# Heads, read-outs and gate blocks interleaved on TensorE, and the last squares of a projection taken block by block

## What was changed

The order of TensorE's list changes at six places, VectorE's at one, and the tail of a projection is split in two.

- NSA heads: the turns and the read-out of the head before stand inside the q product (after 9 and 14 of its 16 matmuls); the scores stand after 2 matmuls of the gate product, not 4. The last head of a group is finished inside the next group's first product, and for the last group between the first runs of the output projection.
- Last pair of layer 1: seven of eight matmuls of GLU blocks 0 and 1 stand before and after the last read-out.
- Projections with a `late` part: the first run of the second pair of blocks is begun before the wait. The first projection now has such a part.
- `unscaled`: the sum for the norm stands after 5 matmuls, not 9.
- VectorE, layer 1: `angles` of the next pair comes after `states(3)`.
- Forget mask: the cumulated gate of head 0 is fetched by a DMA of its own, and its mask is made outside the loop.
- Tail of a projection: the last two blocks of x are added, squared and summed one at a time.

```diff
@@ unscaled
-                    if between is not None and k == 8:
+                    if between is not None and k == 4:
                         between()
@@ block_products(..., late=None, banks_free=(), between=None, begun=0)
+                if late is None:
+                    run(first, lambda j: weights(f, q, 0, j), lambda j: mix[:, lo[j], early], True, begun)
...
+                if between is not None:
+                    between[0]()
                 for sem, value in banks_free:
                     pe.wait_ge(sem, value)
...
                 run(second, form(0), lambda j: sums[1][:, j], True, 0, upto)
+                if between is not None:
+                    between[1]()
                 pe.wait_ge(later_read, after(5 * g - 5))
                 run(third, form(1), lambda j: sums[0][:, j], True, 0, upto)
                 if late is not None:
+                    for n in f.pairs[1]:
+                        if n in (f.pairs[1][0], f.pairs[1][2]) and n is not None:
+                            wait_load(pe, ph, i, n)
+                    for j in range(upto):
+                        pe.matmul(bank[3][:, 0:P], weights(f, 1, 0, j), mix[:, lo[j], early], start=j == 0,
+                                  stop=j == kh - 1)
                     pe.wait_ge(late[1], late[2])
@@ pair (layer 1)
                 if not last:
                     pe.wait_ge(za_used, after(i + 1))
                     product(even1, i + 1, 0, bank[0])
+                    read_two(2)
+                    return
+                pe.wait_ge(za_used, after(PAIRS))
+                pe.wait_ge(y_mixed, after(PAIRS - 1))
+                wait_load(pe, glu, 0, 0)
+                glu_block(0, 0, 7)
                 read_two(2)
+                pe.wait_ge(zb_used, after(PAIRS))
+                glu_block(1, 0, 7)
+
+            def glu_block(b, k0, k1):
+                for k in range(k0, k1):
+                    mm = pe.matmul(bank[b % 2][:, 0:T], tile(glu, b // 2, 8 * (b % 2) + k), mix[:, 16 + k, :],
+                                   start=k == 0, stop=k == 7)
+                if k1 == 8:
+                    mm.then_inc(used, 1)
...
-            pe.wait_ge(y_mixed, after(PAIRS - 1))
-            pe.wait_ge(za_used, after(PAIRS))
-            pe.wait_ge(zb_used, after(PAIRS))
+            pe.wait_ge(y_mixed, after(PAIRS))
...
+                glu_block(b, 7 if b < 2 else 0, 8)
             pe.wait_ge(o_used, after(PAIRS))
             pe.wait_ge(glu_t, after(7))
-            out_proj(fast1, 4, 0, range(8), range(8, 16), sums1, 8, None, ((glu_mixed, after(8)),))
+            out_proj(fast1, 4, 0, range(8), range(8, 16), sums1, 8, (4, glu_mixed, after(8), 4),
+                     ((glu_t, after(8)),))
@@ group (nsa)
-                    product(nsa, i, 4 + 2 * e, bank[0])
                     if e:
+                        product(nsa, i, 4 + 2 * e, bank[0], 0, 9)
                         finish(e - 1, 0)
+                        product(nsa, i, 4 + 2 * e, bank[0], 9, 14)
+                        finish(e - 1, 1)
+                        product(nsa, i, 4 + 2 * e, bank[0], 14, KT)
+                    else:
+                        product(nsa, i, 4, bank[0])
...
-                    product(nsa, i, 5 + 2 * e, bank[1], 0, 4)
-                    if e:
-                        finish(e - 1, 1)
+                    product(nsa, i, 5 + 2 * e, bank[1], 0, 2)
...
-                    product(nsa, i, 5 + 2 * e, bank[1], 4, KT)
-                finish(HPG - 1, 0)
+                    product(nsa, i, 5 + 2 * e, bank[1], 2, KT)
                 if not last:
                     pe.wait_ge(q_ready, after(q_base + 4 * i + 4))
-                    product(nsa, i + 1, 0, bank[0])
-                finish(HPG - 1, 1)
+                    product(nsa, i + 1, 0, bank[0], 0, 9)
+                    finish(HPG - 1, 0)
+                    product(nsa, i + 1, 0, bank[0], 9, KT)
+                    finish(HPG - 1, 1)
+                    return
+                block_products(fast3, 0, 0, range(8), range(8, 16), sums3a, 20, None,
+                               ((z_used, after(g_base + HEADS)), (m_ready, after(s_base + HEADS))),
+                               (lambda: finish(HPG - 1, 0), lambda: finish(HPG - 1, 1)))
+                block_products(fast3, 0, 1, range(8), range(8, 16), sums3a, 20, None,
+                               ((o_used, after(o_base + HEADS)),))
@@ GpSimd: the forget mask
-            for first, last in ((0, 4), (4, HEADS)):
+            for first, last, landed_in in ((0, 1, cum_first), (1, HEADS, cum_in)):
...
-            g.wait_ge(cum_in, 32)
-            with g.Fori(0, HEADS) as i:
+            g.wait_ge(cum_first, 16)
+            forget_mask(0)
+            g.wait_ge(cum_in, 16)
+            with g.Fori(1, HEADS) as i:
@@ VectorE: layer 1
                 states(2)
-                angles(i + 1, i + 1)
+                states(3)
                 v.wait_ge(zb_tanh, after(i + 1))
...
-                states(3)
                 v.wait_ge(za_used, after(i + 1))
...
+                angles(i + 1, i + 1)
@@ VectorE: combine, for the last pair of blocks before a norm (ScalarE squares each block likewise)
+                if final:
...
+                    xb = x[:, ds(4 * block + 2 * q, 1), :]
+                    v.tensor_tensor(xb, xb, block_pair[:, 0:1, :], ALU.add).then_inc(tail_added, 1)
+                    st.mark(add_squares(0))
+                    v.wait_ge(used, done(f.ph, i, 7 * q + 7))
+                    v.tensor_tensor(block_pair[:, 1, 0:P], third, part_b, ALU.add).then_inc(later_read, 1)
+                    v.wait_ge(later_read, after(5 * g + 5))
+                    xb = x[:, ds(4 * block + 2 * q + 1, 1), :]
+                    v.tensor_tensor(xb, xb, block_pair[:, 1:2, :], ALU.add).then_inc(x_added, 1)
...
+                    add_squares(1).then_inc(ssq_ready, 1)
+                    return
```

More of the change, by code:

```diff
@@ L337, in program @@
         raw_ready, first_scaled = signal("raw_ready"), signal("first_scaled")
+        tail_added, tail_squared = signal("tail_added"), signal("tail_squared")
         g_made = signal("g_made")
@@ L370, in program @@
         cum_made = signal("cum_made")
-        cum_out, cum_in = (ctx.enter_context(nc.semaphore(n)) for n in ("cum_out", "cum_in"))
+        cum_out, cum_first, cum_in = (ctx.enter_context(nc.semaphore(n)) for n in (
+            "cum_out", "cum_first", "cum_in"))
         z_tanh, z_used = signal("z_tanh"), signal("z_used")
@@ L540, in norm_of_squares, with block_products @@
                 mm.then_inc(sum_ready, 1)
-            def block_products(f, i, q, lo, hi, sums, sums_needed, late=None, banks_free=()):
+            def block_products(f, i, q, lo, hi, sums, sums_needed, late=None, banks_free=(), between=None,
+                               begun=0):
                 ph, kh = f.ph, f.kh
@@ L563, in block_products @@
                 pe.wait_ge(first_read, after(2 * g - 2))
+                if late is None:
+                    run(first, lambda j: weights(f, q, 0, j), lambda j: mix[:, lo[j], early], True, begun)
                 upto = kh if late is None else late[0]
-                run(first, lambda j: weights(f, q, 0, j), lambda j: mix[:, lo[j], early], True, 0, upto)
+                if late is not None:
+                    run(first, lambda j: weights(f, q, 0, j), lambda j: mix[:, lo[j], early], True, 0, upto)
+                if between is not None:
+                    between[0]()
                 for sem, value in banks_free:
@@ L597, in out_proj @@
                         block_products(f, first, q, lo, hi, sums, sums_needed, None if q else late,
-                                       () if q else banks_free)
+                                       () if q else banks_free, None, late[0] if q else 0)
                 with pe.Fori(start, turns) as i:
@@ L889, in _ @@
             group(GROUPS - 1, True)
-            out_proj(fast3, 4, 0, range(8), range(8, 16), sums3a, 20, None, ((o_used, after(o_base + HEADS)),))
+            out_proj(fast3, 3, 1, range(8), range(8, 16), sums3a, 20)
             out_proj(fast3, 4, 4, range(16, 24), range(24, 32), sums3b, 24)
@@ L952, in keep_raw, with block_reads, columns_of, one @@
                 s.activation(dst, block, ACT.Copy, scale=g).then_inc(raw_ready, 1)
-            def block_reads(f, turns, first, squares, g=None, x_raw=None, scaled=None):
-                with s.Fori(0, turns) as n:
+            def block_reads(f, turns, first, tail=None, g=None, x_raw=None, scaled=None):
+                def columns_of(n, q, c):
+                    return ds(4 * n + 2 * q + c, 1)
+                def one(tile3, k):
+                    return tile3[:, k, :].rearrange("p a t -> p (a t)")
+                def raw_blocks(n, q, only):
+                    if g is not None:
+                        for c in only:
+                            k = columns_of(n, q, c)
+                            keep_raw(one(x, k), g[:, k], one(x_raw, k))
```

(109 more changed lines are left out.)

## The program it belongs to

```python
# layer 1: attention with a relative bias (16 heads) beside an S5 state-space part with a GLU
x = x + concat(attention * silu(za), glu(gelu(s5(u))) * silu(zb)) @ w_out_even
# layer 2: attention with a forget gate (16 heads)
x = x + (forget_attention * silu(z)) @ w_out_odd;  x = rms_norm(x)
# layer 3: hgrn2 (16 heads) beside native sparse attention (nsa: 4 groups of 4 heads)
y = concat(hgrn2(...) * silu(a_g), nsa(...) * silu(b_g)) @ even_w_out
# layer 4: causal convolution and RG-LRU in 10 blocks
x = rms_norm(x + y ...);  hr = rglru(xb);  x = x + (hr * silu(g)) @ odd_w_out
return rms_norm(x)
```

## The kernel as it stood

| | before |
|---|---|
| time, median of 3 runs | 2839.15 us (2837.15 to 2839.62) |
| time of the profiled execution | 2838.43 us |
| its span | 2836.6 us |
| TensorE busy (PE) | 2774.4 us, 98% |
| VectorE, ScalarE, GpSimd busy | 1165.2, 588.4, 216.9 us |
| mean granted TensorE clock | 0.993 |
| TensorE's wait at the last norm's sum (L516, for ssq) | 3.1 us |
| TensorE's wait in the first projection for the sums of the last gate blocks (L552, for L1324) | 1.4 us |
| TensorE's wait in the last projection for the last RG-LRU block (L552, for L1870) | 0.8 us |

### One profiled run, no edit

One profiled execution on the slowest core, in us unless ns is written; L12 is line 12 of the kernel. 1 busy time (PEld: TensorE's weight loads), 2 busy tenths in 40 slices (PEclk: granted clock), 3 DMA queues, 4 the chain that ended last, 5 costly groups with the idle time before them and its releaser, 6 DMA issues.

```text
span 2836.6 us, 45606 instructions
## 1 busy us (share of the span) xinstructions
PE 2774.4 (98%) x17268; PEld 2513.1 (89%) x17268; DVE 1165.2 (41%) x2796; ACT 588.4 (21%) x1317; POOL 216.9 (8%) x451
## 2 busy tenths in 40 slices
PE   8999999999999999999999999999999999999997
PEld 6888878989999999899999989888888999888897
DVE  6666665510100036544445441111113564444555
ACT  3221211211111112333333320111111012222201
POOL 0011110000000000222222210000000000000000
PEclk9999999999999999999999999999999999999998
DMA  6334432444444345333333326333332544444432
GB/s 233 138 132 142 138 114 104 180 148 148 137 144 148 133 148 180 117 132 118 133 132 122 131 104 230 122 131 117 119 119 74 177 160 160 165 152 148 162 149 104
DMA packets 63349, 400.43 MB, mean 141 GB/s; under 512 B 6704, under 2 KB 13376, under 8 KB 16960
## 3 DMA queue, kind: packets, MB, share of 16 engines
q1 hardware_dynamic: 62976, 397.58, 39.9%
q0 software_dynamic: 320, 2.11, 0.2%
HBM read 397.56 MB, written 2.11 MB: 141 GB/s over the span
## 4 chain that ended last, share of the span: by engine, by line
PE 90%; issue 5%; DVE 2%; ACT 1%; DMA 1%; POOL 1%; POOLq 0%; DVEq 0%; ACTq 0%; SPq 0%
PE psum L500 49%; PE psum L552 18%; PE psum L509 12%; PE psum L748 2%; PE psum L910 1%; PE psum L606 1%; PE psum L707 1%; PE psum L850 1%; PE psum L639 1%; PE psum L613 1%; PE psum L629 1%; PE psum L529 1%; PE psum L812 1%; POOL w L1191 0%; PE psum L848 0%
## 5 line engine op out<-in xcount | busy, mean ns | idle before, releaser
L500 PE MATMUL psum<-h,ring 128*128 128x256 f32 x7072 | 1572.4, 380 | 5.4 <-DVE h L1302 5.4
L500 PEld LDWEIGHTS psum<-h,ring 128*128 128x128 f32 x7072 | 1328.5, 190 | 192.1 <-issue 19.3
L509 PEld LDWEIGHTS psum<-ring,h 128*128 128x128 f32 x3072 | 350.3, 192 | 2.5 <-issue 0.2
L509 PE MATMUL psum<-ring,h 128*128 128x128 f32 x3072 | 350.9, 275 | 0.0
L552 PE MATMUL psum<-mix,ring 128*128 128x128 f32 x1792 | 214.5, 276 | 0.0
L552 PEld LDWEIGHTS psum<-mix,ring 128*128 128x128 f32 x1792 | 208.2, 193 | 0.1
L1430 DVE CUSTOM_DVE_ANT_0 score<-psum,near 128x128 f32<-128x128 f32 x96 | 29.2, 354 | 313.4 <-PE psum L606 293.1
L552 PE MATMUL psum<-h,ring 128*128 128x128 f32 x1024 | 119.9, 275 | 1.7 <-DVE h L1324 1.4
L552 PEld LDWEIGHTS psum<-h,ring 128*128 128x128 f32 x1024 | 117.0, 192 | 2.1 <-issue 1.6
L1724 DVE COPY_PREDICATED small<-con,psum 128x256 f32<-128x256 uint32 x128 | 56.8, 444 | 82.4 <-PE psum L751 54.2
L1808 DVE SCALAR_TENSOR_TENSOR mix<-psum,gz 128x256 f32 (+1 forms) x16 | 6.8, 424 | 165.1 <-PE psum L851 165.1
(11 more groups left out here) (383 smaller groups left out, 2760.7 us busy)
## 6 DMA issues: line engine op xcount, KB each, us to landing
ring<-w_out SPq DMA_DIRECT2D x80, 1024.0 KB, 5.3
ring<-w_odd SPq DMA_DIRECT2D x64, 1024.0 KB, 4.9
ring<-w_hgrn SPq DMA_DIRECT2D x64, 1024.0 KB, 4.9
ring<-w_even SPq DMA_DIRECT2D x48, 1024.0 KB, 4.9
ring<-w_nsa SPq DMA_DIRECT2D x48, 1024.0 KB, 4.9
ring<-w_rg SPq DMA_DIRECT2D x40, 1024.0 KB, 4.9
ring<-w_cmp_in SPq DMA_DIRECT2D x8, 1024.0 KB, 4.9
ring<-w_rgg SPq DMA_DIRECT2D x10, 512.0 KB, 5.6
```

Of the source, the lines that this page charges most:

```text
L500: mm = pe.matmul(dst[:, 0:T], tile(ph, n, k), h[:, k, :], start=k == 0, stop=k == KT - 1)
L509: mm = pe.matmul(dst[:, tt * P:(tt + 1) * P], h[:, k, tt * P:(tt + 1) * P], tile(ph, n, k), start=k == 0, stop=k == KT - 1)
```

## Timing with the edit

Faster: a run takes 1.3% less time than it did.

The changed kernel takes 2801.66 us (median of 4 runs, 2799.72 to 2801.85), against 2839.39 us for the kernel before: a ratio of 0.9866, with a 95% interval of 0.9849 to 0.9883. That is 37.7 us less, where the prediction had 30 (2809.5 us) and a range that began at 2803.

What follows compares the result with a forecast made beforehand. The prediction took TensorE, busy for 98% of the span, to set the end. Its gains summed to 31.6 us, of which new small waits may take 2 back: 2809.5 us, range 2803 to 2819.

Steps and rivals of the forecast that it cites:

- It can win only where TensorE stands still, or where its clock is low after such a pause: Whole kernel: TensorE, busy for 98% of the span and keeping all its products, gains only at waits or low clock behind them.
- The seven shorter waits for the read-out of the state: Layer 1, seven turns: VectorE makes states before the next pair's angles, so all 5.7 us of waits go.
- The last pair: End of layer 1: 14 GLU matmuls around the read-out, which is quick again; 2.8 us idle stays; 7 us gained.
- The last NSA head: End of NSA stage: sixteen output projection matmuls fill waits of 3.15 and 1.20 us and the half pace; 7 us.
- The other group ends: NSA stage: three other group ends, which waited 0.85 us each, give 2.5 us.
- the first forget head: First head of the forget stage: its wait goes, 1.7 us.
- The three norms: Waits for the scaled h, 5.4 us: squares taken block by block save about 1.5 us of each chain, 4.5 us.
- The last norm: Norm at the kernel's end: gives 1.2 us of its 3.1.
- The two projections with a late part: Two projections whose late part was to save 2 us.
- New small waits may take 2 us back: Deduction: q copied only two matmuls ahead of the scores, and the projection's second weights asked for earlier, may cost 2 us.
- the way to a slower kernel: All 16 NSA heads: scores wait for q, read-outs for probabilities, low clock follows; 2845 us; slower given 0.02.
- eight terms: The gains summed: 5.7 + 7 + 7 + 2.5 + 1.7 + 4.5 + 1.2 + 2 = 31.6 us.

## Review

### Why the time fell, and why by more than predicted

**The main cause.** TensorE is busy for 98% of the time, and the change takes away its waits (48.0 to 19.6 us) and, with them, most of the stretches at low clock that followed (8.5 us less busy time for the same instructions). The largest part that a run with one edit put back shows is one swap in VectorE's list in layer 1, the states of the last block ahead of the next pair's angles: with it alone put back the kernel took 2811.13 us and not 2801.66, 9.5 us of the 37.7.

**"It can win only where TensorE stands still, or where its clock is low after such a pause": right.** The products are the same, and stages without a wait (the second projection, the RG-LRU blocks) kept their time to 0.01 us. The second half was shown by filling only the longest waits of the kernel before with useless matmuls: 2830.85 us against 2839.1, with the waits as long as they were. Of these 8 us, 6.2 lie at the filled places.

**The seven shorter waits for the read-out of the state, all of their 5.7 us: right.** These turns gave 6.2 us, and with VectorE's old order alone they lost 6.2 again.

**The last pair, 7 us: nearly.** It gave 6.1 us. The idle left for the last y was 1.7 us and not 2.8, but in the profiled execution the clock fell behind it, which cost 1.7 us (100 matmul instructions of the GLU in 23.94 us, in another execution 22.25).

**The last NSA head, "sixteen matmuls of the output projection now fill this: 7 us": near in size, with a cause left out.** The stretch gave 8.2 us. With the turns and the read-out put back ahead of the projection, so that nothing fills the waits, 3.0 us were lost and 5.2 stayed. What kept them is a part of the change that the prediction had listed as a risk alone, the earlier turns and read-outs inside each head. Behind the third read-out VectorE makes the projection's forms (differences of its weights), 3.5 us, and then reads the last scores; with the read-out earlier it reads them 0.8 us after they are complete, not 2.4. With only the inside of the heads put back the wait was 1.13 us and 1.3 us were lost, so that the matmuls in the waits keep 6.9 us without it. Either part hides most of the wait.

**The other group ends, 2.5 us, and the first forget head, 1.7 us: right.** They gave 3.2 and 1.9 us. The waits themselves, three of about 0.85 us and one of 1.73 us, are gone from the trace; neither edit was put back alone.

**The three norms, 4.5 us: right in kind.** Their stages gave 5.3 us, net of about 1 us that the first hgrn head took back. But "squares taken block by block save about 1.5 us of each chain" names half of the mechanism: with TensorE's sum put back behind nine matmuls, and the squares still block by block, 3.2 us were lost. In the second norm the low clock behind two waits (1.10 and 2.19 us) had cost the kernel before another 1.6 us (32 matmul instructions in 8.83 us, now 7.24), which the sum had left out. The last norm gave 1.7 us where 1.2 were counted.

**The two projections with a late part, 2 us: the term most mis-sized.** They gave 4.7 us, 1.7 in the first and 3.0 in the last. Of these 3.0 us, 1.5 belong to the waits: with the late parts put back the last projection lost 1.5 us, and the clock stayed at 1.00. The other 1.5 us was low clock in the profiled execution of the kernel before, granted 0.66 over 5 us behind three waits of 0.79, 0.16 and 0.87 us. That a short wait can bring that too was left out of the sum. But two other executions passed nearly the same waits at 1.00, so this half is in part the luck of one execution; how often the kernel before loses it is not shown.

**"New small waits may take 2 us back": too much, and mostly elsewhere.** The scores never waited for q, so the way to a slower kernel did not open either. New were 0.65 us in the first hgrn head, 0.28 us for a weight load in the last projection, which the prediction had named, and 0.23 us for a form behind the last NSA head. These 1.2 us are contained in the gains above.

So the step that failed is the sum. It forecast 31.6 us less 2. Its eight terms measured 37.3 us with the new waits in them, and the start was 0.7 us later. Of the 7.7 us between 29.6 and 37.3, 2.7 are the two projections with a late part (2 us counted for the waits alone, 4.7 measured), 2.0 the deduction for new waits, 1.2 the last NSA head, and the rest smaller ones. Low clock had been counted behind the two longest waits only; behind the shorter ones it had cost the kernel before 1.6 us in the second norm and 1.5 us in the last projection. Which waits are followed by it in a given execution stays open.

### What to carry to other kernels

- Where one engine is busy nearly all the time, price each of its waits as the wait plus what the instructions behind it lose: compare their mean duration with the same instructions elsewhere. A row with twice the usual duration is as good a find as a row with an idle time.
- Before filling a wait, look at what the engine that ends it did before: here one swap in VectorE's list was worth 9.5 us, the matmuls placed into the two waits of the last head 3.0 us.
- Two remedies for one wait do not add up. Take each away alone before you say which one did it; and when a producer is made earlier, move the consumer forward too.

### What the runs showed of the hardware

The low clock behind a short wait comes in some executions and not in others. Two kernels with the same code up to the GLU have the same wait before it, 1.71 and 1.70 us. The changed kernel, right behind it:

```profile
424.00:428.00 4.00, 3.87 (x11) 3.10 (x11) 1.61 (x4) 0.54 (x2) 0.00 (x0) 0.57 0.73 236
```

The changed kernel with the turns and the read-out of the last NSA head put back ahead of the output projection:

```profile
423.00:427.00 4.00, 3.87 (x19) 3.08 (x18) 1.61 (x4) 0.91 (x2) 0.00 (x0) 1.00 0.53 195
```

The first was granted 0.57 and TensorE ran 11 instructions in 4 us, the second 1.00 and 19 instructions. Of five profiled executions with this code and this wait, three took 23.94 us for the 100 instructions behind it and two 22.25 us. The Trainium skill, "TensorE: Matmul & The Clock Gate", "Part 1: The HAM clock gate", says that the monitor that gates the clock runs free of the kernel, so that where the clock changes varies between runs of one kernel. The traces here agree that it varies: 0.57 against 1.00 for one wait. It is a difference of 1.7 us, more than half of what some experiments here were to show, so their verdicts rest on the stages of the trace and not on the medians alone.

Behind the long waits (7.92 us, and 3.15 with 1.20 us) the trace of the kernel before shows the low level, and so does the 4.70 us wait with VectorE's old order. Among the shorter ones length alone does not tell. Behind 0.33 and 1.20 us, with the turns of the last NSA head put back ahead of the projection, 4 us were granted 0.57. Behind a wait of 2.19 us in the second norm, with only the place of the norm's sum put back, 6 us were granted 1.00. No run here shows a length below which a wait is safe.
